# A two-block network with routed experts: the head of the experts' stages rearranged

## The diff under test

- The last chunk of the mixer's projection is added to x tile by tile instead of as a pair. Its two tiles come from two banks (4 and 2), and the square, the sum of squares and the scaled copy of each tile follow tile by tile.
- The router masks the experts of other groups by a minimum instead of a product and a sum, clears the first choice in one operation instead of two, and keeps slots counted from 1 (the constant `iota` starts at 1), so that no 1 has to be taken off.
- The gate products of each quad's first pair run in four quarters of the features. The first two wait only for the half of the gathered tokens that ScalarE copies. The transposes of the gates' matrix come behind the gate products instead of ahead of them.
- In the first quad, the places of the gate matrices are refilled in four pieces, each behind a quarter of the products, instead of in two.

```diff
-    parts.append(("iota", np.tile(np.arange(CAP, dtype=np.float64), (P, 1))))
+    parts.append(("iota", np.tile(1.0 + np.arange(CAP), (P, 1))))
...
+    PARTS = 4
+    LAST_BANK = (4, 2)
...
 # project (TensorE)
             for j in range(4):
                 claim(1 + j, vec, "x", s, j)
-                if (s, first + j) in AS_LOADED:
+                if j == 3 and after in ROUTED:
+                    claim(LAST_BANK[1], vec, "x", s, j)
+                    tile_products((s, first + j), LAST_BANK, ready, x, ks=ks)
+                elif (s, first + j) in AS_LOADED:
...
 # sums_of_tokens (TensorE)
-            else:
-                PE.wait_ge(acted, "sq", s, 3)
-            for tt in range(TT):
-                for j in range(2):
+            for j in range(2):
+                if q == 3:
+                    PE.wait_ge(acted, "sq", s, 3, *(() if j else ("half",)))
+                for tt in range(TT):
...
 # quad (TensorE)
             gather(1).then_inc(products.up("gather", l, qd, 1), 1)
-            claim(5, acted, "spread", l, qd)
-            PE.wait_ge(vec, "pick_g", l, qd)
-            transposes(5, pick_g).then_inc(products.up("pickT", l, qd), 1)
             PE.wait_ge(acted, "xs", l, qd)
-            PE.wait_ge(vec, "xs", l, qd)
...
-                    if 2 * qd + pr + m == 0:
-                        gate_up(pr, m, matrix, range(KD // 2)).then_inc(products.up("gu", l, 0, 0, "half"), 1)
-                        gate_up(pr, m, matrix, range(KD // 2, KD)).then_inc(products.up("gu", l, 0, 0), 1)
+                    if pr + m == 0:
+                        for i in range(PARTS):
+                            if 2 * i == PARTS:
+                                PE.wait_ge(vec, "xs", l, qd)
+                            ins = gate_up(pr, m, matrix, range(i * KD // PARTS, (i + 1) * KD // PARTS))
+                            if i == PARTS - 1:
+                                ins.then_inc(products.up("gu", l, 2 * qd, 0), 1)
+                            elif qd == 0:
+                                ins.then_inc(products.up("gu", l, 0, 0, i), 1)
+                        claim(5, acted, "spread", l, qd)
+                        PE.wait_ge(vec, "pick_g", l, qd)
+                        transposes(5, pick_g).then_inc(products.up("pickT", l, qd), 1)
                         continue
...
 # square_for_tokens (ScalarE)
+            if q == 3:
+                for f in range(2):
+                    ACT.wait_ge(vec, "x", before[s], 3, *(() if f else ("half",)))
+                    S.activation(squares_of_moe[:, KD - 2 + f, :], xT[:, KD - 2 + f, :], ACTF.Square).then_inc(
+                        acted.up("sq", s, 3, *(() if f else ("half",))), 1)
+                return
...
 # VectorE
+        def last_pair_to_x(s, key, scale):
+            for f in range(2):
+                k, event = KD - 2 + f, ("x", s, 3, *(() if f else ("half",)))
+                DVE.wait_ge(products, key, f)
+                V.scalar_tensor_tensor(xT[:, k, :], bank[LAST_BANK[f]][:, f * T:(f + 1) * T], scale, xT[:, k, :], ALU.mult, ALU.add).then_inc(
+                    vec.up(*event), 1)
+                DVE.wait_ge(vec, *event)
+                V.tensor_scalar(hT[:, k, :], xT[:, k, :], GAIN[after_of(s)][:, k:k + 1], None, ALU.mult).then_inc(
+                    vec.up("h", after_of(s), k), 1)
...
 # route (VectorE)
-            e4 = lg[:, :, N_GROUPS:].rearrange("p a (g j) -> p a g j", g=N_GROUPS)
-            seq(V.tensor_scalar(tmp_e.rearrange("p a (g j) -> p a g j", g=N_GROUPS), in_g, -1.0, -NEG, ALU.add, ALU.mult))
-            for tt in range(TT):
-                seq(V.tensor_tensor(e4[:, tt], e4[:, tt], in_g[:, tt], ALU.mult))
+            seq(V.tensor_scalar(tmp_e.rearrange("p a (g j) -> p a g j", g=N_GROUPS), in_g, -2.0 * NEG, NEG, ALU.mult, ALU.add))
             ev = lg[:, :, N_GROUPS:]
-            seq(V.tensor_tensor(ev, ev, tmp_e, ALU.add))
+            seq(V.tensor_tensor(ev, ev, tmp_e, ALU.min))
             first_max(one1, ev, C("rank_e"), N_EXP, col_of[3], col_of[1])
-            seq(V.tensor_scalar(tmp_e, one1, 2 * NEG, None, ALU.mult))
-            seq(V.tensor_tensor(ev, ev, tmp_e, ALU.add))
+            seq(V.scalar_tensor_tensor(ev, one1, 2 * NEG, ev, ALU.mult, ALU.add))
...
             seq(V.scalar_tensor_tensor(posm, k_view(bank[7][:, 0:TT * N_EXP], N_EXP), 1.0, chosen, ALU.add, ALU.mult))
-            seq(V.tensor_scalar(posm, posm, -1.0, None, ALU.add))
...
 # experts (SyncE)
-                    for i in range(2):
-                        SP.wait_ge(products, "gu", l, 0, 0, *(() if i else ("half",)))
+                    for i in range(PARTS):
+                        SP.wait_ge(products, "gu", l, 0, 0, *(() if i == PARTS - 1 else (i,)))
                         for m in (n, n + 1):
-                            piece(l, m, i, 2)
+                            piece(l, m, i, PARTS)
```

More of the change, by code:

```diff
@@ L504, in tile_products @@
                     PE.wait_ge(*ready(k))
-                    ins = triple(bank[b][:, f * T:(f + 1) * T], [v[:, f, k, :] for v in w],
+                    ins = triple(bank[b[f] if isinstance(b, tuple) else b][:, f * T:(f + 1) * T], [v[:, f, k, :] for v in w],
                                  [v[:, k, :] for v in x], n == 0, n == KD - 1)
@@ L559, in sums_of_tokens @@
                 PE.wait_ge(pooled, "ss", s)
-            else:
-                PE.wait_ge(acted, "sq", s, 3)
             x = k_view(square_sum, T) if q == 2 else pair(squares_of_moe, 3)
-            for tt in range(TT):
-                for j in range(2):
+            for j in range(2):
+                if q == 3:
+                    PE.wait_ge(acted, "sq", s, 3, *(() if j else ("half",)))
+                for tt in range(TT):
                     ins = mm(bank[5 * tt][:, 0:1], x[:, j, tt * P:(tt + 1) * P], C("mean")[:, 0:1],
                              start=q == 2 and j == 0, stop=q == 3 and j == 1)
-                if q == 3:
-                    ins.then_inc(products.up("ms", s, tt), 1)
+                    if q == 3 and j == 1:
+                        ins.then_inc(products.up("ms", s, tt), 1)
         def ab():
@@ L1406, in project @@
                     lo(ahead[j])
+                if j == 3 and after_of(s) in ROUTED:
+                    last_pair_to_x(s, (s, first + j), scale)
+                    continue
                 DVE.wait_ge(products, (s, first + j), 1)
```

## The computation

```python
for layer in range(DEPTH):                     # DEPTH = 2
    h = rms_norm(x, norm_mix_g[layer])
    x = x + mixer(h)                           # layer 0: mixer_ab, layer 1: mixer_rglru
    h = rms_norm(x, norm_ffn_g[layer])
    x = x + hierarchical_moe(h, ...)
...                                            # final norm, then the second block

def hierarchical_moe(h, w_rg, b_rg, w_re, b_re, w_gate, w_up, w_down):
    g_idx = argmax(h @ w_rg + b_rg)            # one of 4 groups
    e_sel = (h @ w_re + b_re) of that group    # 8 experts in a group
    top_val, top_idx = lax.top_k(e_sel, 2)
    gates = g_prob * softmax(top_val)
    ...
    for each of 32 experts e, on the tokens that chose it:
        hid = silu(xb @ w_gate[e]) * (xb @ w_up[e])     # 1024 -> 512
        out += (hid @ w_down[e]) * gate                 # 512 -> 1024
```

## Where the time went without the edit

| | |
|---|---|
| median of 3 runs | 2188.39 us (2185.8 to 2193.14) |
| profiled execution, own time | 2191.45 us |
| profiled execution, span | 2189.5 us |
| PE busy | 1908.8 us, 87% |
| DVE busy | 929.1 us, 42% |
| ACT busy | 648.8 us, 30% |
| DMA, mean over the span | 284 GB/s |
| granted TensorE clock | 0.953 of full speed |

### Profiler output for the unedited kernel

How to read it: one execution, slowest core, us unless ns; L and a number is a source line. 1 busy time by engine, 2 the same in 40 slices (tenths; PEclk the granted TensorE clock), 3 DMA queues, 4 the chain that set the end, 5 groups by cost and what they waited for, 6 DMA issues and landing times.

```text
span 2189.5 us, 35293 instructions
## 1 busy us (share of the span) xinstructions
PE 1908.8 (87%) x15894; PEld 1579.1 (72%) x15894; DVE 929.1 (42%) x1304; ACT 648.8 (30%) x933; POOL 39.2 (2%) x46
## 2 busy tenths in 40 slices
PE   8977766667788876776789999999999999999999
PEld 7944433333686443433459999999999999999999
DVE  4722110011662111111146557666557556766555
ACT  6310000000561000000034445444445444535443
POOL 0000000000000000000000002000000000300000
PEclk9999989989899998889899999999999999999999
DMA  9689999999839999999975444345545554435551
GB/s 399 257 369 429 427 428 428 428 428 421 337 139 387 428 427 428 428 427 428 425 286 193 175 172 174 135 175 192 185 181 175 191 176 171 173 116 202 185 191 59
DMA packets 61644, 622.64 MB, mean 284 GB/s; under 512 B 6832, under 2 KB 6960, under 8 KB 10288
## 3 DMA queue, kind: packets, MB, share of 16 engines
q1 hardware_dynamic: 61488, 620.32, 70.6%
HBM read 619.24 MB, written 1.05 MB: 283 GB/s over the span
## 4 chain that ended last, share of the span: by engine, by line
PE 62%; DMA 25%; DVE 9%; ACT 3%; issue 1%; SPq 0%; DVEq 0%
PE ps L479 13%; PE ps L481 13%; PE ps L480 13%; PE ps L710 7%; DMA expert_ring_a<-in_moe_w_down 7%; DMA dense_ring<-in_moe_w_down 7%; PE ps L698 4%; DMA dense_ring<-in_moe_w_up 4%; DMA work<-in_moe_w_down 3%; DMA dense_ring<-in_dense 3%; PE ps L687 3%; PE ps L957 3%; DVE w_lo L1364 2%; PE ps L721 2%; DMA spare_place<-in_moe_w_down 2%
## 5 line engine op out<-in xcount | busy, mean ns | idle before, releaser
L479 PE MATMUL ps<-h_hi,w_hi 128*128 128x256 f32 x2048 | 585.5, 286 | 12.5 <-DVE w_lo L1364 5.6
L1364 DVE TENSOR_TENSOR w_lo<-dense_ring,w_hi 128x1024 fp32r<-128x1024 f32 x374 | 451.9, 1226 | 334.7 <-ACT w_hi L996 334.1
L480 PE MATMUL ps<-h_lo,w_hi 128*128 128x256 f32 x2048 | 581.3, 284 | 0.0
L481 PE MATMUL ps<-h_hi,w_lo 128*128 128x256 f32 x2048 | 581.3, 284 | 0.0
L996 ACT CAST w_hi<-dense_ring 128x1024 fp32r<-128x1024 f32 x374 | 383.2, 1044 | 262.5 <-PE ps L481 238.7
L479 PEld LDWEIGHTS ps<-h_hi,w_hi 128*128 128x128 f32 x2048 | 395.0, 193 | 15.8 <-DVE scratch L1953 6.7
L480 PEld LDWEIGHTS ps<-h_lo,w_hi 128*128 128x128 f32 x2048 | 394.9, 193 | 0.3
L481 PEld LDWEIGHTS ps<-h_hi,w_lo 128*128 128x128 f32 x2048 | 394.9, 193 | 0.0
L1683 DVE TENSOR_TENSOR work<-work,ps 128x256 f32<-128x256 f32 x32 | 13.5, 421 | 493.2 <-ACT work L1190 493.2
L479 PE MATMUL ps<-hid_hi,w_hi 128*128 128x256 f32 x704 | 199.6, 283 | 1.4 <-DVE w_lo L1364 1.4
L480 PE MATMUL ps<-hid_lo,w_hi 128*128 128x256 f32 x704 | 199.2, 283 | 0.0
(11 more groups left out here) (278 smaller groups left out, 2296.6 us busy)
## 6 DMA issues: line engine op xcount, KB each, us to landing
dense_ring<-in_dense SPq DMA_DIRECT2D x204, 1024.0 KB, 4.8
expert_ring_a<-in_moe_w_gate SPq DMA_DIRECT2D x20, 2048.0 KB, 42.3
expert_ring_b<-in_moe_w_up SPq DMA_DIRECT2D x20, 2048.0 KB, 41.0
dense_ring<-in_moe_w_gate SPq DMA_DIRECT2D x18, 2048.0 KB, 40.4
expert_ring_a<-in_moe_w_up SPq DMA_DIRECT2D x16, 2048.0 KB, 41.3
dense_ring<-in_moe_w_down SPq DMA_DIRECT2D x16, 2048.0 KB, 35.9
expert_ring_a<-in_moe_w_down SPq DMA_DIRECT2D x15, 2048.0 KB, 44.6
expert_ring_b<-in_moe_w_down SPq DMA_DIRECT2D x14, 2048.0 KB, 45.0
```

The lines of the kernel that those rows point to most:

```text
L479: mm(o, w[0], x[0], start=start, stop=False, **kw)
L480: mm(o, w[0], x[1], start=False, stop=False, **kw)
L481: return mm(o, w[1], x[0], start=False, stop=stop, **kw)
L1364: V.tensor_tensor(half_of(key, f, 1), tile_of(slot(key), key, f), half_of(key, f, 0).bitcast(F32), ALU.subtract).then_inc(remainder.up(key ...
```

## Expected

The weight stream, about 430 GB/s once running, was taken to set the end of both expert stages. Three terms of 0.9 us made 2.7 us per stage, 5.4 in two, hence 2183.0 us, range 2179.0 to 2188.0.

## Measured

About level: a run takes 0.14% less time than it did.

The changed kernel takes 2185.38 us (median of 20 runs, 2184.0 to 2188.56), against 2188.61 us for the kernel before in the same comparison. The ratio is 0.9986, with a 95% interval of 0.9979 to 0.9992: 3.2 us less, 1.7 to 4.6 us by the interval.

What follows compares the result with a forecast made beforehand.

Steps and rivals of the forecast that it cites:

- The third part that the prediction counted: First refill in each expert stage: issued behind a quarter of the gate products instead of a half, 0.9 us off.
- The end follows the weight stream, and time at the head of an expert stage passes to the end in full: Both expert stages: bringing the first refill forward by less than six microseconds comes back in full, once per stage.
- Fewer router operations win 0.9 us per stage: Router at each expert stage's head: four small VectorE operations in a row go, about 0.9 us with their gaps.
- The wait of 0.9 us between gather and gate products goes: Between gather's end and gate products: the wait for transposes and the second half's copy goes, 0.9 us.
- Adding the last chunk by tiles wins nothing: Last projection chunk: the last pair's square ends before TensorE, busy with other products, starts on its sums; no gain.
- The strongest way to a slower end: Refill stream: four additional pieces per matrix pair each pay 1.7 us, 6.8 us lost per stage, 2196.6 us; slower 0.06.

Runs made afterwards that it cites:

- eighths: The changed kernel with eight refill parts instead of four, pieces of 256 KB with rows of 2 KB: 2185.68 us, ratio 0.9988.

## Looking back

### Why the prediction was right in direction and 2 us too far

The prediction said 2183.0 us, 5.4 less than before, within 2179.0 to 2188.0; 2185.38 was measured, 3.2 us less. The main cause of the gain is the shorter way to the first gate products of each expert stage: fewer router operations, and no wait between gather and gate products. From the first sums behind the mixer's last projection to the gate products, 20.27 and 19.59 us passed before and 18.65 and 18.21 after. The third part that the prediction counted, the refill in quarters, brought nothing. That the time lies in the range all the same is owed to the range's width of 9 us, and not to that term.

- *The end follows the weight stream, and time at the head of an expert stage passes to the end in full.* Right. With 16 operations more in the router, meant to cost 4.2 us at each stage's head, the first refill came 5.0 and 5.4 us later in the trace, 10.4 in both, and the kernel took 9.8 us longer than the changed kernel, give or take 2.9.
- *Fewer router operations win 0.9 us per stage.* Right. From the router's first operation to the end of the tokens' selection, the second stage took 9.20 us before (669.54 to 678.74) and 8.28 after (668.69 to 676.97).
- *The wait of 0.9 us between gather and gate products goes.* Right: in the changed kernel the gate products start at the instant at which the gather ends, 682.74 us. Only the gather itself was slower in this trace, 6.62 and 5.64 us instead of 6.43 and 5.36. That is within what it varies by: its 32 products took 5.1 to 6.8 us over all traces of this study, and in the kernel before 6.43 us at a granted TensorE clock of 0.57 and 5.36 at 0.69.
- *The first refill follows a quarter of the gate products instead of a half, 0.9 us earlier, and that much comes off.* This step failed. The refill was issued 0.9 us earlier, 1.13 us behind the start of the gate products instead of 1.99. But in pieces of 512 KB the same bytes (5 MB in the first stage, 8 in the second) took longer from the first issue on: 16.57 against 14.83 us in the first stage, 21.39 against 20.45 in the second. The prediction counted the earlier issue in full and put this cost at nothing in its sum. Over three kernels with such quarters (the changed one, the one with the quarters alone, and the one with the longer router), two stages each, it is 1.1 us in the mean, against 0.9 won. With halves of 1 MB put back and the rest of the change kept, the refill ran as before (14.85 and 20.46 us), and the kernel took 2184.99 us, not measurably slower than with quarters (0.9989 and 0.9986 of the time before, each give or take some 0.0008). With the quarters alone in the kernel before, it was not faster: 1.0011 of the time before, 1.0002 to 1.0020. With the timing of halves and pieces of 512 KB, the refill took 1.6 us longer in the mean than in pieces of 1 MB, so smaller pieces cost without any earlier issue.
- *Adding the last chunk by tiles wins nothing.* Right: from the first sums behind the last projection to the router's logits there were 3.52 and 3.90 us before, and 3.51 and 4.06 after, and TensorE was busy through it in both. No run tried this part alone.
- *The strongest way to a slower end: each additional small piece pays the 1.7 us from issue to first bytes, 6.8 us per stage.* That small pieces slow the stream came true, but at 1.1 us and not in that way. The 1.7 us were too long themselves: in the kernel before, the first packets of the refill started 0.95 us behind its issue in both stages. And the pieces don't each pay this way, since several are under way at once; what is lost is a slower rise, one or two dips in the next six microseconds, and 3% of the pace with rows of 4 KB.

Without the failed term the sum is 1.8 us per stage, 3.6 in two, near the 3.2 measured; counted in the profiled pair's stream it is 2.2. Before and after differ by so little that single runs don't show it: runs of one kernel spread over 2 to 9 us.

The time from the first sums to the landed bytes, both stages together, goes with the time of the whole kernel in all that were tried. By it the changed kernel stands 2.2 us ahead of the kernel before, halves put back 3.1, eighths 2.2, one quarter first 4.7, and small pieces with the timing of halves 1.4; the quarters alone stand 2.3 us behind, and the longer router 7.4. The ratios of the runs, in the same order, give 3.1, 2.4, 2.6, 5.0 and 1.3 us ahead, and 2.4 and 6.8 behind. With one trace for each kernel, agreement within a microsecond is in part luck, but it is what one expects if the stream's start at the two heads sets the end.

On the size of a transfer, the Trainium skill's page "DMA: Bandwidth & Descriptors", in its section "Rules for kernel authors", asks for 1 MiB per DMA or more for the best rate. The runs here agree as far as they go: with the rest of the change kept, refills of 1 MB took the time of before to 0.02 us, and those of 512 KB took 1.1 us longer in the mean.

What is open: why the stream dips some five us behind its first issue when it comes in pieces of 512 KB. In the first stage of the changed kernel SyncE's third issue took 1.88 us, which fits the dip there; in the second it took 0.41, and there was a dip all the same. When only the first quarter was issued early, in 512 KB, and the rest in 1.5 MB, the refill still took 0.7 and 0.9 us longer than in halves, and why is open too. So is what the granted clock adds: its mean over an execution is 0.950 in the changed kernel and 0.953 to 0.954 in the kernel before. In the profiled pair it is lower inside an expert stage, for one (0.83 instead of 0.90 from 400 to 500 us), where both streams run at 428 GB/s; whether any of it reaches the end was not tested.

### What to carry to other kernels

Where a stream of large transfers sets the end and stands still at a stage's head, cut the chain that releases its first transfer: time added there came back at the end in full, once per stage, and time taken out did so within the noise. To release it in smaller pieces is another matter: price the pieces by the time at which the same bytes have landed, not by the time at which the first is issued. Here pieces of half the size were issued 0.9 us earlier, and the stream behind them stood 0.2 us later in the mean.

### What the runs showed that was not expected

The ends of the expert stages differ between the profiled executions by nearly as much as the whole change is worth, in a part of the program that the change leaves as it was. The last down products are 32 instructions in either stage. The chain of waits of the kernel before has them as:

```profile
544.52 7.08 PE ps L710 x32
...
1106.65 9.83 PE ps L710 x32
```

and that of the changed kernel, in the first expert stage:

```profile
544.38 8.78 PE ps L717 x32
```

The windows of the kernel before at the end of the second stage (window and its length, busy time of PE, PEld, DVE, ACT and POOL, granted TensorE clock, DMA share, GB/s):

```profile
1096.80:1101.30 4.50, 0.36 (x8) 0.00 (x0) 0.00 (x0) 0.00 (x0) 0.00 (x0) 1.00 1.01 408
1101.40:1106.40 5.00, 3.79 (x34) 1.83 (x34) 0.65 (x2) 0.38 (x1) 0.00 (x0) 0.56 1.03 411
1106.65:1112.40 5.75, 5.75 (x14) 1.29 (x16) 0.00 (x0) 0.00 (x0) 0.00 (x0) 0.52 1.02 418
1112.40:1116.50 4.10, 4.05 (x20) 0.91 (x16) 0.00 (x0) 0.00 (x0) 0.00 (x0) 1.00 0.79 332
```

TensorE waits for the last up matrices (0.36 us busy of 4.5), then works at a granted clock near 0.5, the lower of its two levels (1.2 GHz), for some ten microseconds, and then at 1.00. The down products take 9.83 us instead of 7.08. In the changed kernel the same fell on the first stage:

```profile
544.50:551.00 6.50, 6.50 (x24) 1.54 (x26) 0.00 (x0) 0.00 (x0) 0.00 (x0) 0.74 1.02 422
```

There the down products took 8.78 us. Over all eight traces of this study these 32 products took 7.1 us at six of the sixteen stage ends, and 7.8 to 9.8 us, from the first's start to the last's end, at the others. The first stage of the changed kernel ended 1.55 us later than before (553.18 against 551.63 us) although its stream was ahead; in the second stage the changed kernel had the full clock from 1101 us on, and ended 5.58 us earlier (1110.92 against 1116.50) with a lead of 2.4 us in the stream. The trace thus gives the pair 4.6 us where the medians give 3.2. What decides how long the lower level lasts after such a wait the runs don't show: in the second stage of the changed kernel it was over in under four microseconds (at 0.50 to 0.68 from 1097 to 1101 us, at 1.00 behind that). In such a kernel a single pair of traces should be compared by the stretch that was changed, not by its span.
